# Resting GpSimd during rstd chains, splitting the second layer's narrow weight tiles on VectorE, and merging the constant loads

## The edit

Four things are done. GpSimd waits at every rstd but the last until it is made. In the second layer only the key and value tiles of `w_in` and the tiles of `w_ckv` keep their low part on GpSimd; the 24 tiles of the queries, `w_out`, `w_cq` and `w_co` have it on VectorE. The rstd of one column over the full width (the second layer's mix, cross, ffn and final norms) is made by Newton steps of two operations in place of three. The constants are put together into `first`, `tables` and `later`, all three loaded on ScalarE's queue.

```diff
@@ split_engines
-    return ("act", "dve" if name in ("w_gu", "w_down") else "pool")
+    kv = name == "w_ckv" or name == "w_in" and tile[3] == 4
+    return ("act", "pool" if kv else "dve")
@@ sync
-                if i == 3:
-                    for dst, src in ((ROT[:, :, :, :], tables), (SINKS[:, :], sinks.broadcast_to([P, DEPTH * HA]))):
-                        sp.dma_start(dst, src).then_inc(tables_landed, 16)
-                if i == 4:
-                    for dst, src in ((MASKS[:, :], masks), (CONV[:, :, :], conv), (PICK[:, :, :], pick), (VALID[:, :], valid)):
-                        sp.dma_start(dst, src).then_inc(constants_landed, 16)
@@ gpsimd
+                elif it[0] == "rstd" and it[2] != "final":
+
+                    pool.wait_ge(rs_ready, number[it])
@@ tensor
-            pe.wait_ge(const_landed, 16 * 2)
+            pe.wait_ge(first_landed, 16)
@@ scalar
-                if (c, t) == (0, 0):
-                    act.dma_start(EYE[:, :], eye).then_inc(const_landed, 16)
                 if (c, t) == (0, 2):
-                    act.dma_start(GC[:, :], gain_cols).then_inc(const_landed, 16)
+                    act.dma_start(FIRST[:, :], first).then_inc(first_landed, 16)
+            act.dma_start(ROT[:, :, :, :], tables).then_inc(tables_landed, 16)
+            act.dma_start(LATER[:, :], later).then_inc(later_landed, 16)
@@ vector
+            def rstd_one(first):
+
+                c = slice(first, first + 1)
+                v, y, z, h = SV[:, c], RS[:, c], SN[:, c], SI[:, c]
+                own(nc.vector.tensor_scalar(v, ST[:, c], 0.5 / D, 0.5 * EPS, ALU.mult, ALU.add))
+                own(nc.vector.tensor_scalar(h, v.bitcast(I32), 1, None, ALU.logical_shift_right))
+                own(nc.vector.tensor_scalar(y.bitcast(I32), h, -1, 0x5F3759DF - (1 << 22) - (1 << 31), ALU.mult, ALU.add))
+                for _ in range(3):
+                    own(nc.vector.scalar_tensor_tensor(z, y, y, v, ALU.mult, ALU.mult))
+                    own(nc.vector.scalar_tensor_tensor(y, z, 1.5, y, ALU.subtract, ALU.mult))
+
@@ vector, rstd
-                    rstd(first, n, 512 if what in ("oa", "ob") else D)
+                    if n == 1 and what not in ("oa", "ob"):
+                        rstd_one(first)
+                    else:
+                        rstd(first, n, 512 if what in ("oa", "ob") else D)
```

More of the change, by code:

```diff
@@ L65 @@
 MASK_COLS = B_REST + SEQ + P
+GAIN_COLS = DEPTH * len(COLUMNS) * KD
+FIRST_COLS = P + GAIN_COLS + DEPTH * HA + NT + 1
+LATER_COLS = MASK_COLS + DEPTH * 4 * NF + NT * P
 R_A, R_B0, R_XK, R_W, R_COLS = 0, 6144, 10240, 4096, 12288
@@ L560, in __init__, with trunk_kernel @@
         assert len(self.number) == len(self.items)
-def trunk_kernel(nc, plan, x_in, mem_in, weights, gain_final, gain_cols, sinks, conv, tables, masks, masks_own, pick, valid, eye,
-                 out):
+def trunk_kernel(nc, plan, x_in, mem_in, weights, gain_final, first, tables, later, masks_own, out):
     number, total = plan.number, plan.total
@@ L590, in trunk_kernel @@
         JUNK = sb("squares_unused", [P, 512])
-        MASKS = sb("masks", [P, MASK_COLS])
+        LATER = sb("masks_conv_pick", [P, LATER_COLS])
+        MASKS = LATER[:, 0:MASK_COLS]
+        CONV = LATER[:, MASK_COLS:MASK_COLS + DEPTH * 4 * NF].rearrange("p (l c) -> p l c", l=DEPTH)
+        PICK = LATER[:, MASK_COLS + DEPTH * 4 * NF:LATER_COLS].rearrange("p (t c) -> p t c", t=NT)
         ROT = sb("rope_tables", [P, 2, NT + 1, HD])
         ROTS = sb("rope_tables_times_rstd", [P, 2, NT + 1, HD])
[L594 to L599, removed]
+        FIRST = sb("eye_gains_sinks_valid", [P, FIRST_COLS])
+        EYE = FIRST[:, 0:P]
+        GC = FIRST[:, P:P + GAIN_COLS]
+        SINKS = FIRST[:, P + GAIN_COLS:P + GAIN_COLS + DEPTH * HA]
+        VALID = FIRST[:, P + GAIN_COLS + DEPTH * HA:FIRST_COLS]
         SINK = sb("minus_sink", [P, HA])
@@ L613, in trunk_kernel @@
         PS = ctx.enter_context(nc.psum_tensor("ps", [P, 8, 512], F32))
-        const_landed, tables_landed, constants_landed = sem("const_landed"), sem("tables_landed"), sem("constants_landed")
+        first_landed, tables_landed, later_landed = sem("first_landed"), sem("tables_landed"), sem("later_landed")
         x_landed = [[sem(f"x_landed{t}_{c}") for c in range(2)] for t in range(NT)]
@@ L1122, in do @@
                     dense_free(it)
-                    pe.wait_ge(constants_landed, 16 * 4)
+                    pe.wait_ge(later_landed, 16)
                     for t in range(NT):
@@ L1534, in do @@
                     if what == "ffn":
-                        dve.wait_ge(constants_landed, 16 * 4)
+                        dve.wait_ge(first_landed, 16)
+                        dve.wait_ge(later_landed, 16)
                         own(nc.vector.tensor_tensor(RS[:, first:first + n], RS[:, first:first + n],
@@ L1545, in do @@
                         if l == 0:
-                            dve.wait_ge(tables_landed, 16 * 2)
+                            dve.wait_ge(tables_landed, 16)
                         at = slice(first, first + n)
@@ L1556, in do @@
                 elif kind == "sinks":
-                    dve.wait_ge(tables_landed, 16 * 2)
-                    dve.wait_ge(*((masks_landed, 16) if l else (constants_landed, 16 * 4)))
+                    dve.wait_ge(first_landed, 16)
+                    if l:
+                        dve.wait_ge(masks_landed, 16)
                     own(nc.vector.tensor_scalar(SINK[:, :].rearrange("p (h v) -> p v h", v=2),
@@ L1618, in do @@
                     col, u = column(l, stage, i), unit(l, stage, i)
-                    dve.wait_ge(const_landed, 16 * 2)
+                    dve.wait_ge(later_landed, 16)
                     dve.wait_ge(scored, number[("score",) + it[1:]])
@@ L1821, in core_constants @@
         "masks_own": np.concatenate(own, 1).astype(np.float32),
-        "pick": np.ascontiguousarray(pick.reshape(NT, P, P).transpose(1, 0, 2)),
-        "valid": np.ascontiguousarray(valid.astype(np.float32)),
+        "pick": pick.reshape(NT, P, P).transpose(1, 0, 2).reshape(P, NT * P),
+        "valid": valid.astype(np.float32),
     }
@@ L1843, in lay_out @@
         "gain_final": i["g_final"].reshape(1, D),
[L1844 to L1847, removed]
-    }
+    }
+    gain_cols = cols.transpose(3, 0, 1, 2).reshape(P, -1)
+    sinks = np.broadcast_to(i["sink_a"].reshape(1, -1), (P, DEPTH * HA))
+    conv = taps.reshape(DEPTH, 4, NF, P).transpose(3, 0, 2, 1).reshape(P, -1)
     cores = []
@@ L1852, in lay_out @@
         x[0:length] = i["x_" + stream][0]
+        own = core_constants(length, first, last)
         cores.append({"x_in": x, "mem_in": np.ascontiguousarray(i["mem_" + stream][0]),
-                      **core_constants(length, first, last), **same})
+                      "first": np.concatenate([np.eye(P, dtype=np.float32), gain_cols, sinks, own["valid"]], axis=1),
+                      "later": np.concatenate([own["masks"], conv, own["pick"]], axis=1),
+                      "tables": own["tables"], "masks_own": own["masks_own"], **same})
     return cores
```

## The program it belongs to

```python
def trunk(x, mem, ...):                         # two layers, D = 1024, float32
    for l in range(2):
        x = x + token_mixer(rms_norm(x, g_mix[l]), ...)      # banded + dilated attention, each output rms-normed
        x = x + cross_attention(rms_norm(x, g_cross[l]), rms_norm(mem, g_mem[l]), ...)
        x = x + conv_ffn(rms_norm(x, g_ffn[l]), ...)         # D_FF = 2816
    return rms_norm(x, g_final)

def rms_norm(x, g):
    return x * rsqrt(mean(x * x, axis=-1) + 1e-6) * g
```

## Baseline

| what | value |
|---|---|
| time, median of 3 (lowest to highest) | 1116.47 us (1111.21 to 1133.56) |
| profiled execution: its time, span | 1113.32 us, 1111.5 us |
| TensorE (PE) busy | 1015.3 us, 91% |
| VectorE (DVE) busy | 631.1 us, 57% |
| ScalarE (ACT) busy | 500.0 us, 45% |
| GpSimd (POOL) busy | 378.9 us, 34% |
| low parts on GpSimd | 124 tiles, mean 2405 ns |
| granted TensorE clock, mean of core 4 | 0.946 |

### One profiled run, no edit

How to read it: one execution, slowest core, us unless ns; L and a number is a source line. 1 busy time by engine, 2 the same in 40 slices (tenths; PEclk the granted TensorE clock), 3 DMA queues, 4 the chain that set the end, 5 groups by cost and what they waited for, 6 DMA issues and landing times. The chain is left out here.

```text
span 1111.5 us, 15823 instructions; the slowest of 8 cores (1107.6 to 1111.5 us)
## 1 busy us (share of the span) xinstructions
PE 1015.3 (91%) x5728; PEld 869.1 (78%) x5728; DVE 631.1 (57%) x1193; ACT 500.0 (45%) x937; POOL 378.9 (34%) x194
## 2 busy tenths in 40 slices
PE   5899999888999989999999999998898886789996
PEld 5898898767888778888888888887777685667885
DVE  4447666676356667762266603715334647668996
ACT  3356656655455443232132312224444663546763
POOL 0543222114343234444435444442384158300000
PEclk9999999999999999999999999999998898668887
DMA  8321111212242113323223332321652126548991
GB/s 255 102 77 40 48 49 38 77 39 77 77 114 77 57 57 95 113 80 111 95 95 95 95 97 94 112 93 61 190 144 84 39 96 183 157 143 253 304 313 67
DMA packets 34636, 122.09 MB, mean 110 GB/s; under 512 B 4224, under 2 KB 4480, under 8 KB 34432
## 3 DMA queue, kind: packets, MB, share of 16 engines
q1 hardware_dynamic: 32832, 116.77, 34.2%
q10 hardware_dynamic: 1728, 4.30, 1.2%
HBM read 120.53 MB, written 0.52 MB: 109 GB/s over the span
## 5 line engine op out<-in xcount | busy, mean ns | idle before, releaser
L771 POOL TENSOR_TENSOR w_lo<-w_landed_tile,w_hi 128x1024 fp32r<-128x1024 f32 x124 | 297.8, 2405 | 490.0 <-ACT w_hi L774 490.0
L1014 PE MATMUL ps<-w_hi,x_turned 128*128 128x256 f32 (+1 forms) x1152 | 263.9, 314 | 7.9 <-DVE x_turned L1586 5.0
L1014 PE MATMUL ps<-x_turned,w_hi 128*128 128x512 f32 (+1 forms) x784 | 240.9, 389 | 0.1
L774 ACT CAST w_hi<-w_landed_tile 128x1024 fp32r<-128x1024 f32 x140 | 146.4, 1050 | 181.4 <-PE ps L1014 175.4
L1014 PEld LDWEIGHTS ps<-w_hi,x_turned 128*128 128x128 f32 x1152 | 195.3, 195 | 17.9 <-issue 8.8
L1014 PE MATMUL ps<-w_hi,regions 128*128 128x512 f32 (+1 forms) x588 | 190.3, 400 | 2.0 <-DVE regions L1584 2.0
L1014 PE MATMUL ps<-w_lo,x_turned 128*128 128x256 f32 (+1 forms) x576 | 175.7, 305 | 0.0
L1014 PEld LDWEIGHTS ps<-x_turned,w_hi 128*128 128x128 f32 x784 | 145.7, 188 | 29.6 <-DVE x_turned L1586 0.5
L1014 PE MATMUL ps<-x_turned,w_lo 128*128 128x512 f32 (+1 forms) x392 | 151.8, 387 | 0.0
L1014 PEld LDWEIGHTS ps<-w_hi,regions 128*128 128x128 f32 x588 | 116.7, 202 | 24.3 <-issue 2.6
L1014 PE MATMUL ps<-regions 128*128 128x512 f32 (+4 forms) x546 | 111.4, 402 | 5.9 <-DVE regions L1586 2.7
(11 more groups left out here) (141 smaller groups left out, 1338.4 us busy)
## 6 DMA issues: line engine op xcount, KB each, us to landing
w_landed_tile<-weights_dram SPq DMA_DIRECT2D x164, 512.0 KB, 3.6
x_residual<-weights_dram SPq DMA_DIRECT2D x52, 512.0 KB, 5.9
masks<-masks_dram SPq DMA_DIRECT2D x1, 1216.0 KB, 17.9
x_residual<-x_in_dram ACTq DMA_DIRECT2D x4, 256.0 KB, 10.5
x_residual<-x_in_dram SPq DMA_DIRECT2D x4, 256.0 KB, 7.4
scratch<-mem_in_dram ACTq DMA_DIRECT2D x2, 512.0 KB, 5.9
attention_out<-mem_in_dram ACTq DMA_DIRECT2D x2, 512.0 KB, 6.6
masks<-masks_own_dram ACTq DMA_DIRECT2D x1, 512.0 KB, 3.6
```

Source lines behind the costliest of these rows:

```text
L771: ins = eng.tensor_tensor(lo, src, hi.bitcast(F32), ALU.subtract)
L774: ins = eng.copy(hi, src) if plan.engines[i][0] == "act" else eng.tensor_copy(hi, src)
L1014: ins = pe.matmul(dst, lhsT, rhs, start=start, stop=stop, skip_group_check=True)
```

## Measured

Run time went down by 1.5%.

The changed kernel takes 1096.12 us (median of 4 runs, 1095.14 to 1098.03). Against the kernel before, run beside it, the ratio is 0.9846 with a 95% interval of 0.9802 to 0.9889, which of 1116.5 us is 17.2 us less (12.4 to 22.1). The ratios leave out executions in which the cores of one die ran long at a lower clock, the medians do not, so differences are taken from the ratios. The profiled execution has a span of 1093.4 us.

The account below looks back on a forecast made before the run. TensorE was taken to bound the kernel, busy over 90% of the span. Terms 8 + 3 + 3 + 2 + 2 + 0.6 + 0.5, about 19 us, less 3 us, took 16 us off 1116.5 us: 1100 us, range 1089 to 1111 us.

Parts of the forecast that it names:

- In the first layer the resting costs and gives nothing, as TensorE hardly stops: First layer: GpSimd's waiting at the rstd chains was expected to bring no gain, since TensorE hardly stops there.
- the second layer's B norm would come down from 13.4 us to 2.4 us by the rest: Second layer's attention: with GpSimd at rest, twelve short operations of about 2.4 us, worth 8 of TensorE's 8.9 us wait.
- 30 us of splits fit into VectorE's idle time: Second layer: 24 narrow tiles moved to VectorE at 1.23 us each, 30 us of work, fit into its idle time.
- 3 us of cost from its order: A deduction of some 3 us for VectorE waiting in its own order for ScalarE's halves.
- GpSimd's full load from 812 to 840 us: Second layer: moving narrow tiles off the full GpSimd removes perhaps 3 us of TensorE's 5.0 us of gaps there.
- 2 us for the clock: From 924 to 952 us: the granted clock of 0.76 should rise a little, worth 2 us.
- 3 us for the cross norm: Second layer's cross-attention norm: fewer stretched operations and the shortened form gain 3 us, partly in a wait reaching 2.5 us.
- 2 us for GpSimd's load: From 924 to 952 us: moving narrow tiles off the nearly full GpSimd removes 2 us of TensorE's gaps.
- the 0 to 1 us booked: Start: one load behind only two halves of x may land slightly sooner, gaining 0 to 1 us.
- 0.6 us was booked: End: the final norm's chain loses three operations, 0.6 us with the waits between.
- the fear of 1120 us: Masks' big load takes bandwidth from first weights while splits hold VectorE up in attention, ending at 1120 us; slower: 0.03.

## Looking back

### Why the prediction was right in its total and wrong in its parts

**The outcome.** 1100 us was forecast, with 1089 to 1111 us as the range and no change beyond 2% as the likeliest case; 1096.1 us was measured, a ratio of 0.985. The main cause is that GpSimd rests while VectorE makes an rstd, and in this kernel the rest earns its time in the first layer: with GpSimd resting in the first layer alone, every stage, that is the stretch from one norm's rstd chain to the next, is within 0.7 us of the changed kernel's. With the rest alone taken out the kernel measured 0.9939 of the kernel before (0.9920 to 0.9958), with the rest in and the tiles not moved 0.9864, with both out 0.9970. By these ratios, of 1112.75 us, resting is worth 10.3 us with the tiles moved and 11.8 us without; the move 2.0 us with the rest, which lies inside the intervals, and 3.4 us without it, where they just overlap; the merged loads and the shorter Newton steps together 3.3 us. The second of these, 11.8 us, is the firmest, as its two kernels were measured beside each other with narrow intervals.

**"In the first layer the resting costs and gives nothing, as TensorE hardly stops" failed.** This is the step that missed most. The first layer ended 8.7 us earlier. The norm behind the B heads had two Newton operations of 2.3 us in place of 0.16 us; the part of `x_turned` behind them came late, and TensorE waited 3.2 us and then ran for 3 us at a granted clock of 0.50. The stage from that norm to the cross norm alone became 4.6 us shorter, also with GpSimd resting at that single chain. At the ffn norm one operation took 2.4 or 2.5 us, TensorE waited 1.5 to 1.7 us behind it, and the stage from there gave 2.6 us; with the rest neither the long operation nor the wait is left. TensorE was busy for 91% of the span, and yet two single waits there were worth 7 us; the prediction read the share and not the waits. Not every stretched operation counts: the cross norm of that layer had one of 2.3 us too, it is gone with the rest, and TensorE's wait of 1.5 us behind that norm is the same in both kernels.

**That the second layer's B norm would come down from 13.4 us to 2.4 us by the rest, worth 8 us, came true for another reason.** The chain does run in 2.3 us, and its 8.9 us wait is gone. But it is the move that cleared it: with the rest taken out and the tiles on VectorE every operation there is still at 0.16 us, for GpSimd has nothing to do. With the rest and without the move the chain takes 7.1 us and TensorE waits 1.7 to 2.5 us, as GpSimd first finishes the three tiles ahead of the rstd in its order. The prediction took the rest to act at once.

**That 30 us of splits fit into VectorE's idle time, for 3 us of cost from its order, was mis-sized, and for 812 to 840 us it had the wrong sign.** The two stages ahead of the second layer's B norm grew by 7.0 us. Splits of 1.23 us took up to 3.4 us beside GpSimd's, and what stood behind them in VectorE's order made TensorE wait 3.7 us in one place and 3.2 us in another. Of GpSimd's full load from 812 to 840 us a gain of 3 us had been expected. With the eight query tiles there given back to GpSimd, the kernel took 1092.4 us and those stages were 3.6 us shorter. TensorE did wait for GpSimd in that window of the kernel before, but the tiles that moved were only part of it: 0.7 and 0.9 us for low parts, and 2.4 us for a rotary sum in `probs` that stood behind three splits in GpSimd's order. Those are tiles of keys and values, which did not move, and after the change that wait is still 2.1 us.

**The second layer behind the B norm** was nearly right in size. From the B norm's chain to the cross norm's, 8 us for the chain and 2 us for the clock were booked, and the stage gave 10.7 us: on core 4 TensorE's idle time fell from 8.9 to 0.6 us, and its busy time from 19.1 to 16.5 us, as the granted clock rose from 0.77 to 1.00. The stage behind it gave 5.9 us, where 3 us for the cross norm and 2 us for GpSimd's load were booked. Of these 5.9 us, 3.2 us are there also with neither rest nor move, where TensorE's clock was 0.79 in place of 0.64 in that stage, so they are not due to either.

**The start and the end.** The first matmul came 1.2 us earlier (medians of eight cores), just above the 0 to 1 us booked, and nothing of that was left at the first attention norm (175.3 us in both): between the two, TensorE's waits add up to 3.7 us in place of 2.1 us, most of it one wait of 2.3 us for GpSimd's rotary sums at 40 us. The last chain was 2.1 us long after 2.5 us, a gain of 0.4 us where 0.6 us was booked. The large load of masks took 19.6 us to land. In the first 45 us VectorE's waits for weight tiles add up to 12.0 to 13.4 us on the cores, where it was 9.5 to 10.8 us; whether that load causes it is not shown, and as the kernel with nothing but the merged loads and the shorter steps is 3.3 us faster than the one before, the fear of 1120 us had no ground.

**Sum.** 16 us were forecast and 17 us measured because a missed gain of 8.7 us in the first layer stood against a loss of 7.0 us in the second, where a gain of 3 us less 3 us for the order had been booked; the rest of the second layer came out near what was booked. That the two errors nearly cancel is luck. The spans of the two traces differ by 20.6 us (medians of eight cores) and the ratio gives 17.2 us (12.4 to 22.1), so the parts are good to some 3 us in all, mostly in the second layer, where TensorE's clock was lower in the trace of the kernel before.

### What to carry to other kernels

When one engine stretches another's small operations, look for every chain in which it happens and then for the ones with a wait of the bounding engine behind them, not only for the longest wait: three operations stretched to some 2.3 us in a layer that looked full were worth 7 us, nearly as much as the most visible gap of 8.9 us. Count a stop of TensorE at more than its length where the clock falls behind it: here 3.2 us of idle time cost 4.9 us. A rest works only from where the resting engine comes to it in its own order; taking its work away there clears the chain fully, but what the work then holds up on the other engine has to be counted. A full engine is a limit only where another one waits for it, and moving work away helps only if that wait stands behind the work that moves.

### What the runs showed of the hardware

A VectorE operation of one to four columns with two inputs from SBUF that begins beside a GpSimd split ends when that split ends. In the kernel with rest but without move, the operation that began at 912.38 us took 0.69 us, to 913.07 us, where the first of GpSimd's two splits (910.66 us, 4.76 us for both) is over by half of that, 913.04 us; the next one ends at 915.44 us, GpSimd's second split at 915.42 us. Only one got through per GpSimd operation, since GpSimd's next had begun before VectorE's next. In the kernel before, over all eight cores, 128 Newton operations began during a split, and every one ended within 0.03 us of that split's end. The chains' `TENSOR_SCALAR` operations, with one tensor input, were not held in any of 72 such cases, and neither was the `SCALAR_TENSOR_TENSOR` with one input from PSUM, 0.74 us beside other splits, as the one at 910.08 us in the changed kernel. A `COPY` of 512 columns with one input was held, though: 2.48 us on six cores of the kernel before, where it takes 0.43 us with no split beside it. The long splits on VectorE fit in as well: in the changed kernel all 40 of them that began during a GpSimd split ended 1.1 us after it, as the one from 906.73 to 910.16 us beside GpSimd's from 906.15 to 909.07 us. By the Trainium skill, SBUF — State Buffer, section "SBUF: two separate sides", VectorE and GpSimd contend for a shared pair of ports, an exclusive lock for the whole instruction, which a VectorE operation with two SBUF inputs takes against a GpSimd one that reads SBUF, as does one in a 2-port perf mode. The trace agrees, in which operations were held and in when they were let go; whether the `COPY` ran in such a mode is not shown by any run.

TensorE's granted clock fell to 0.50 (1.2 GHz) after its longer stops. In the kernel without rest it is 1.00 through the stop from 268.4 to 271.6 us, then 0.50 from 273 to 276 us; in the changed kernel, without that stop, it stays at 1.00. On core 4 of the kernel before and of the changed one and core 3 of the kernel without rest, TensorE stops eleven times for 3.0 to 8.9 us in its work up to 985 us, and each time some 3 us at 0.50 begin within 2 us after the stop. Of the shorter stops some are followed by it (2.3 us at 38 us in the changed kernel) and others are not (2.2 us at 234 us there).

In the second layer's feed-forward part a higher clock bought almost nothing. The whole stage in the kernel before and in the changed one, core 4 of each:

```profile
989.83:1105.14 115.31, 109.92 (x459) 91.21 (x457) 98.94 (x153) 73.19 (x88) 0.00 (x0) 0.81 0.78 242
```

```profile
967.70:1081.89 114.19, 98.31 (x459) 79.93 (x457) 98.72 (x151) 72.80 (x88) 0.00 (x0) 0.98 0.74 244
```

The clock rose from 0.81 to 0.98 and TensorE's busy time fell by 11.6 us, yet the stage became only 1.1 us shorter: TensorE waits more, on ScalarE's `attention_out` above all. VectorE is busy for 98.9 and 98.7 us, and from 1036 to 1064 us for 25.8 of 28 us in the kernel before and 25.9 us in the changed one, with the weights coming at 313 and 305 GB/s and the DMA engines at 0.99 and 0.95. Which of the two sets the pace is not shown. Without rest and without move the clock is 0.98 over this stage too, so neither of them raised it.
